# The last two prompt blocks' exponentials, squares and square roots, moved on ScalarE from the sample's up-projection to the head of its down projection

### Which function is being tuned?

```python
def rglru_direction(xc, h0, w_a, b_a, w_x, b_x, lam, reverse):
    r = jax.nn.sigmoid(einsum(xh, w_a) + b_a)
    i = jax.nn.sigmoid(einsum(xh, w_x) + b_x)
    log_a = -LRU_C * r * jax.nn.softplus(-lam)
    a = jnp.exp(log_a)
    b = jnp.sqrt(-jnp.expm1(2.0 * log_a)) * (i * xc)      # sqrt(1 - a^2)
    _, h = lax.associative_scan(_lin_combine, (a, b), axis=1, reverse=reverse)
    return h
...
def conv_ffn(h, p, grid):
    z = h @ p["ffn_up"]                                   # 1024 -> 6144
    z = dw_conv(z, p["ffn_conv_w"], p["ffn_conv_b"], FFN_CONV_LEFT)   # width 3
    g, val = jnp.split(z, 2, axis=-1)
    return (jax.nn.silu(g) * val) @ p["ffn_down"]         # 3072 -> 1024
```

### What does the change do?

One line of ScalarE's part of the prompt changes. For the first pair of blocks it waits for one more step, as before. For the second pair it waits for `LAST`, which only `side.rest()` sets, so the four exponentials, four squares and four square roots of blocks 2 and 3 run one after another behind the last SiLU of the up-projection and ahead of the first GELU of the prompt's `y` projection.

```diff
@@ ScalarE, prompt() @@
             for pair in range(2):
                 if pair == 1:
                     for c in (2, 3):
                         for d in range(2):
                             yield from side.until(32 + 2 * (c % 2) + d)
                             gates(c, d)
-                yield
+                yield from side.until(side.n + 1 if pair == 0 else LAST)
                 for i in range(4):
                     c, d = 2 * pair + i // 2, i % 2
                     s, dc = ls_p[i], d * 4 + c
```

### What does the profiler show before the change?

One profiled execution on the slowest core, in us unless ns is written; L12 is line 12 of the kernel. 1 busy time (PEld: TensorE's weight loads), 2 busy tenths in 40 slices (PEclk: granted clock), 3 DMA queues, 4 the chain that ended last, 5 costly groups with the idle time before them and its releaser, 6 DMA issues.

```text
span 740.5 us, 9547 instructions; the slowest of 8 cores (736.7 to 740.5 us)
## 1 busy us (share of the span) xinstructions
PE 615.1 (83%) x3100; PEld 276.3 (37%) x3100; DVE 471.3 (64%) x547; ACT 411.0 (56%) x509; POOL 149.5 (20%) x181
## 2 busy tenths in 40 slices
PE   0457776957749879999977989999999999999993
PEld 0122233426304324444432434445544444344441
DVE  1256977867996548959979859940133347789213
ACT  1447686779773568756595695223233367666311
POOL 2001001010100100322233210211101027975302
PEclk9967886979658979999999999999999999999997
DMA  8997815581594604883333343799637655999923
GB/s 179 227 215 175 131 18 85 99 142 30 125 196 191 110 7 84 117 154 70 58 58 57 58 72 60 174 159 169 120 74 115 113 97 92 210 188 178 164 40 113
DMA packets 23334, 87.45 MB, mean 118 GB/s; under 512 B 2805, under 2 KB 3061, under 8 KB 22264
## 3 DMA queue, kind: packets, MB, share of 16 engines
q0 software_dynamic: 18720, 63.58, 52.9%
q1 hardware_dynamic: 4568, 23.27, 9.4%
HBM read 144.11 MB, written 6.30 MB: 203 GB/s over the span
## 4 chain that ended last, share of the span: by engine, by line
PE 51%; DVE 19%; ACT 12%; issue 10%; DMA 6%; DVEq 1%; POOL 0%; ACTq 0%; POOLq 0%
PE psum_all L752 15%; PE psum_all L801 11%; DMA sb_wring<-wada 6%; PE psum_all L897 5%; PE psum_all L883 3%; DVE ft_p L1666 3%; PE psum_all L684 3%; PE psum_all L549 3%; PE psum_all L739 2%; PE psum_all L514 2%; DVE ft_p L1669 2%; PE psum_all L860 2%; DVE ft L1605 2%; ACT ft L1216 2%; DVE x L1421 1%
## 5 line engine op out<-in xcount | busy, mean ns | idle before, releaser
L752 PE MATMUL psum_all<-h,sb_wring 128*128 128x512 bf16 x768 | 178.2, 389 | 16.3 <-DVE ft L1608 9.8
L752 PEld LDWEIGHTS psum_all<-h,sb_wring 128*128 128x128 bf16 x768 | 75.4, 99 | 115.5 <-issue 33.3
L1605 DVE SCALAR_TENSOR_TENSOR ft<-psum_all,sb_pp,ft 128x1008 f32<-128x1008 f32 x48 | 60.6, 1263 | 30.0 <-ACT ft L1216 29.8
L1216 ACT ACTIVATE ft<-psum_all,sb_pp 128x1024 f32<-128x1024 f32 x48 | 57.1, 1196 | 37.6 <-PE psum_all L752 37.5
L1608 DVE SCALAR_TENSOR_TENSOR ft<-psum_all,sb_pp,ft 128x1008 f32<-128x1008 f32 x48 | 60.9, 1268 | 5.0
L801 PE MATMUL psum_all<-hid,sb_wring 128*128 128x512 bf16 x264 | 58.8, 379 | 0.9 <-DVE hid L1595 0.9
L465 PE MATMUL psum_all<-sb_csil,sb_wring 128*128 128x2 bf16 x384 | 11.9, 164 | 41.7 <-DMA sb_wring<-wada 19.8
L1666 DVE SCALAR_TENSOR_TENSOR ft_p<-psum_all,sb_pp,ft_p 128x510 f32<-128x510 f32 x48 | 35.7, 744 | 16.2 <-ACT ft_p L1277 16.2
L883 PE MATMUL psum_all<-h_p,sb_wring 128*128 128x512 bf16 x192 | 42.6, 379 | 1.4 <-DVE ft_p L1669 1.4
L356 POOL DMA_DIRECT2D sb_wring<-wup x36 | 20.0, 558 | 117.0 <-PE psum_all L684 51.8
L883 PE MATMUL psum_all<-h_p,wring 128*128 128x512 bf16 x192 | 42.2, 379 | 1.6 <-DVE ft_p L1669 1.6
(11 more groups left out here) (195 smaller groups left out, 1063.4 us busy)
## 6 DMA issues: line engine op xcount, KB each, us to landing
sb_wring<-wup POOLq DMA_DIRECT2D x36, 512.0 KB, 6.7
sb_wring<-wada POOLq DMA_DIRECT2D x24, 512.0 KB, 14.1
x<-xs SPq DMA_DIRECT2D x4, 2048.0 KB, 18.4
sb_wring<-wdn POOLq DMA_DIRECT2D x20, 384.0 KB, 11.3
sb_wring<-win POOLq DMA_DIRECT2D x13, 512.0 KB, 6.8
wring<-wup POOLq DMA_DIRECT2D x12, 512.0 KB, 9.2
wring<-wdn POOLq DMA_DIRECT2D x12, 384.0 KB, 14.1
xres<-xs SPq DMA_DIRECT2D x4, 1024.0 KB, 17.3
```

Source lines behind the costliest of these rows:

```text
L752: ins = pe.matmul(ps[:, b + t, :], lhsT=wcol(s, k, h), rhs=h2[:, k, cols(t)], start=k == 0, stop=k == 7)
L1216: act.activation(out=ft[:, o, h, :], in_=wide(b), func=AF.Identity, bias=pp[:, pcols("fb", fc)], scale=pp[:, pcols("fw", 48 + fc)]).then_i ...
L1605: dve.scalar_tensor_tensor(out=sv[:, :, 1:64], in0=pv[:, :, 0:63], scalar=pp[:, pcols("fw", fc)], in1=sv[:, :, 1:64], op0=ALU.mult, op1=AL ...
```

### How long did it take before?

| what | value |
|---|---|
| three runs | 742.28, 746.1 and 814.92 us, median 746.1 |
| the profiled execution | 742.27 us, span of its slowest core 740.5 us |
| spans of the 8 cores | 736.7 to 740.5 us |
| TensorE matmuls, busy | 615.1 us, 83% of the span |
| VectorE, busy | 471.3 us, 64% |
| ScalarE, busy | 411.0 us, 56% |
| GpSimd, busy | 149.5 us, 20% |
| chain that ended last | PE 51%, DVE 19%, ACT 12%, issue 10%, DMA 6% |

### What was expected?

TensorE should pace the sample's up-projection, but ScalarE's side work stops it; 3.44 us of idle time plus about 1.0 us of slower matmuls give 4 to 5 us saved, the price at the head hidden: 739.5 us, range 735 to 744.

### What happened to the run time?

Run time went down by 0.73%.

The changed kernel takes 737.91 us (median of 7 runs), the kernel before 741.99 us (7 runs, the three of the table and four taken beside the changed kernel). The ratio is 0.9927, with a 95% interval of 0.990 to 0.9955: about 5.4 us faster, between 3.3 and 7.4; the two medians lie 4.1 us apart, inside that interval. One of the seven runs of each kernel fell into a slower state of the chip (814.92 and 816.44 us), and the ratio leaves it out. The profiled execution took 737.39 us, its slowest core 735.6.

A forecast was written before the change was run, and what follows sets the result against it.

The forecast's parts named there:

- The main cause: Sample's up-projection: 12.8 us of ScalarE work for the prompt's second pair starves VectorE, so TensorE stands still 3.44 us.
- The clock term: Up-projection behind the pause: 112 matmuls at 230 ns each against 221 in a later stage, about 1.0 us saved.
- The later stages simply move earlier: Stages after the head of the down projection: they start earlier, with no further gain or loss named.
- The price at the head: Head of the down projection: 10.2 us of ScalarE work fits 10.94 us idle; first residual some 2.5 us later, hidden.
- the rival: Prompt's projections, second half: late scans make TensorE wait some 8 us against 4.5 gained, about 749 us; no separate chance.

### Why was the prediction right, and where its terms were off?

**The main cause was named rightly.** The prediction was that ScalarE's 12.8 us for the second pair of prompt blocks (7.67 us of passes, 5.12 us of four table loads) hold back the sample's taps until TensorE stands still, and that taking them out of the loop gives that time back. It does: the stop of 3.44 us and the slower matmuls behind it are gone, and the last 208 up-projection matmuls (the loop stretch) take 44.89 us on every core instead of 50.14 to 51.58. The measured time is 737.91 us; 739.5 was forecast, with 735 to 744. The 739.5 stands for a level before of about 744 (739.5 + 4.5); the runs put it at 741.99, from which the forecast saving of 4 to 5 us gives 737 to 738.

**What makes the stop is lateness against a fixed head start.** The prediction said only that VectorE starves and the banks stay full. The traces give the size. With the change, where the stretch starts at 415.96 on core 6, its second half tile begins the first tap at 424.43, 8.47 us in, and ends the second tap at 427.08; TensorE refills those banks with the fifth half tile, four times 3.45 us behind the start, at 429.77. In the kernel before, TensorE resumed at 441.75, 0.14 us behind the end of the tap that it waited for (441.61). So a tap may come 429.77 - 427.08 - 0.14 = 2.55 us late for nothing. The timeline of VectorE before, core 1, where the stretch starts at 417.17:

```profile
428.47 1.27 DVE L1605 SCALAR_TENSOR_TENSOR ft<-psum_all,sb_pp,ft 128x1008 f32<-128x1008 f32 x1 [3.64 <-ACT ft L1216]
...
438.97 1.27 DVE L1605 SCALAR_TENSOR_TENSOR ft<-psum_all,sb_pp,ft 128x1008 f32<-128x1008 f32 x1 [4.69 <-ACT ft L1216]
440.34 1.27 DVE L1608 SCALAR_TENSOR_TENSOR ft<-psum_all,sb_pp,ft 128x1008 f32<-128x1008 f32 x1
```

The second half tile's tap at 428.47 is 11.30 us in, 2.83 late; the fourth's at 438.97 is 21.80 in, where 15.38 is on time: 6.42 late. 6.42 - 2.55 = 3.87 us, and TensorE's matmuls resumed 441.75 - 417.17 - 96 x 0.2158 = 3.86 us behind time (the 3.44 us are the idle time of the last wait alone). That the two agree is no test of the 0.14 us, which were read from this wait; the run with one block, below, is one. With the passes in the loop and no table loads the same tap came 17.53 - 15.38 = 2.15 us late, under 2.55, and TensorE never stopped. With the table loads in the loop and no passes it came 16.91 - 15.38 = 1.53 us late, and nothing stopped either. With the whole work in one block of the loop, on core 4, the second half tile's tap came 17.25 us in, 8.78 late: 8.78 - 2.55 = 6.23, and TensorE resumed 438.33 - 418.29 - 64 x 0.2158 = 6.23 us behind time, though its block has one table load less. So the cause is neither the loads nor the passes alone but both together, where they make one tap later than the banks' head start.

**The clock term was too small.** The prediction took 1.0 us for the matmuls behind the stop, from 230 ns each on one core against 221 in a row of a later stage. That row's time contains the end of its last matmul; by starts (496.50 to 503.40) its 32 matmuls take 216 ns each. By starts, the cost behind the stop was 25.56 - 24.17 = 1.39 us on four cores and 26.98 - 24.17 = 2.81 on the other four; the stop counted 3.86 us where 3.44 were taken. The loop stretch saved 5.25 to 6.68 us, not 4 to 5. Right behind the stop the granted clock was 0.50, the lower level (436 to 440 us on core 0). The Trainium skill (TensorE: Matmul & The Clock Gate, Part 1: The HAM clock gate) says that the half rate is the default and activity releases it; the 0.50 there agrees.

**"The later stages simply move earlier" was half wrong.** On four of eight cores the clock falls to 0.50 behind the prompt's small spatial-gating matmuls, which it did on no core before, and 1.67 us go back. The slowest core shows the sum: from core 1 before to core 6 after the span falls by 4.9 us, of which 5.25 are the loop stretch, 1.21 an earlier start of it, 0.12 the end, and 1.68 are lost to this dip. That the sum of the forecast came out near the measured time is partly luck, these two errors against each other.

**The price at the head was rightly put at nothing, but for a thinner reason.** Forecast were 10.2 us of work in 10.94 us of idle time; it took 10.18, and the stretch from the first down-projection matmul to the prompt's `u` projection (the head stretch) stayed at 29.19 us. VectorE's first residual moved by 20.90 - 18.11 = 2.79 us, with 2.5 forecast, unseen by TensorE. So the rival is out by which those late scans hold TensorE for some 8 us and the time is about 749 (that sum started from 746.1 us before, the forecast from about 744). But it was said that TensorE needs the banks of the GELU chain only at the `u` projection. It needs the first GELU's bank at once, for the third tile of `y`, and already waits 0.39 us for it. With the squares made twice there, 2.91 us more, the head stretch grew by 2.17. The change fits by 0.73 us. The Trainium skill (ScalarE: Activation LUTs, What ACT_TABLE_LOAD costs) puts a switch at about 1.28 us for the load and 1.38 for a drain; the trace agrees on the load, and the drain isn't seen: the first load starts 0.02 us behind the end of the SiLU before it, and the exponentials start 1.30 us behind the load's start. By the page's figure the block would be an estimated 13.0 us and would not have fitted.

**Still open:** why the later dip comes. In one execution each, it shows on 4, 5 and 6 of 8 cores in the three kernels without a long stop, and on none of 24 in the three with one (3.44, 6.06, and 2.60 us at the head). The small wait of 0.36 or 0.37 us ahead of it is there on all 48 cores of the six kernels, so it isn't the wait alone. No run here tells what decides it.

### What carries over to other kernels?

In this loop over a ring of PSUM banks, side work was free as long as no tap came later than the ring's head start (2.55 us), and lateness beyond it came out in full as a stop (6.23 us beyond it, 6.23 us of stop, with the work in one block); so look at the lateness of single taps, not at busy sums, and split or move the block that tips it. Move it to where its engine waits for another, and measure what is left there: here 0.73 us of 10.94. A stop of TensorE can cost more than its length: here 1.4 to 2.8 us on top of 3.86 and 1.7 to 2.0 on top of 6.23, but nothing on top of a wait of 2.60 us at the head, where the granted clock stayed at 1.00.

### What did the runs show of the hardware that was not expected?

The same stop of 3.44 us cost 1.39 us behind it on some cores and 2.81 on others, by how long the lower clock level was granted. A wait of 0.37 us among small matmuls was followed by the lower clock too, for 1.67 us lost, on 15 of 24 cores in the kernels without a long stop, and on none of 24 in the others, where the wait is the same. A square that waits for the one before it on ScalarE started 0.71 us behind that one's start, and one that doesn't wait 0.54 us, so eight squares in dependent pairs took 5.08 us where four independent ones took 2.17.
